# Three gate products' steps taken from behind the last scores and put ahead of the context item's transpositions, in each of six attentions

## The chip, the cores and the metric

The kernel runs on one core of a Trainium2 chip. The metric is the device time of the whole program in microseconds. Everything is in 32-bit floats.

## The reference, cut to what matters

Each of two layers (DEPTH = 2) works on 640 tokens (512 latent tokens in four tiles of 128, and one tile of 128 context tokens). Three attentions run on the same modulated input h, and each has a gate of its own:

```python
ga, gb, gc = jnp.split(jax.nn.sigmoid(h @ w_gate_l + b_gate_l), N_BRANCH, axis=-1)
y = (ga * (oa @ w_br_l[0]) + gb * (ob @ w_br_l[1]) + gc * (oc @ w_br_l[2])) @ w_o_l
```

oa is a differential attention (p0 - lambda * p1, 4 heads), ob a neighbourhood attention (8 heads), oc a grouped-query attention (8 query heads, 2 key heads). Each is softmax(q k^T) v; latent queries read their latent keys and 128 cached keys, context queries read only context keys. A mixture of experts closes the layer. The gate products h @ w_gate do not depend on the attention at all, which is why they can be done at any moment beside it.

## The kernel before, in words

The order of the work is written out by hand for each engine, and engines meet only at semaphores. For layer 0 and then layer 1, the loop `for br in range(3)` runs project, attend and merge for branch 0, 1 and 2; that makes six attentions.

**Items and slots.** `attend(br)` goes through 18 slots. Item 0 is the context tile with all its heads; items 1 to 16 are the pairs (two heads b, latent tile r). In slot s TensorE computes the scores of item s (L1524), then transposes the probabilities of item s-1 (L1587; for item 0 as well; branch 2 has a third group, L1583), then mixes item s-1 with the values (L1602, L1607 for item 0, L1619 and L1624 for the others). Slot 17 has no scores. Between those groups `fill(br, n)` puts n steps of the gate products. The table FILL[br] has three numbers (before, between, after) for each slot:

```python
for s in range(SLOT_COUNT):
    before, between, after = FILL[br][s]
    fill(br, before)
    if s < ITEMS:
        scores(br, s)
    fill(br, between)
    if s:
        for c in range(min(chunks(br, s - 1), 2)):
            transpose_probs(br, s - 1, c)
        fill(br, after // 2)
        if chunks(br, s - 1) == 3:
            transpose_probs(br, s - 1, 2)
        fill(br, after - after // 2)
        mix_values(br, s - 1)
```

**Gate steps.** A branch has 112 steps: four pairs of column blocks (0 to 3), each with seven products of four steps. A step is one matmul of a 128x128 weight with 128x320 tokens (L1248, 320 columns); it leaves two records in the trace. The seven products of a pair are LOW_LOW, CROSS, HIGH_LOW, DOWN, ACROSS, LATE, HIGH_HIGH, in this order, in two accumulation banks by turns. VectorE adds the results together (L2446 for CROSS, L2448 for DOWN, L2450 and L2451 for ACROSS, L2453 for LATE, L2455 for HIGH_HIGH), ScalarE copies LOW_LOW (L2069) and makes the sigmoid of HIGH_LOW, LATE and HIGH_HIGH (L2052). The first step of a product waits for the product two before it to be taken out of the bank: LATE waits for VectorE's addition of DOWN, HIGH_HIGH for those of ACROSS, CROSS of the next pair for that of HIGH_HIGH. CROSS waits besides for the sum of weights that VectorE makes (L2417 and then L2419, `cross_sum`), DOWN and LATE for two more sums (L2421, L2424).

**VectorE's order in slot s.** Maximum of item s (L2540; in branch 1 L2539 first); in branches 1 and 2 the output of a finished unit (L2600, L2602), every fourth slot; additions of the products that are complete by the end of the `between` steps of slot s; up to two sums of weights for the next pair; in branch 0 the output (L2596 and three more) here; `finish(s)`, the normalised probabilities of item s (L2570 to L2578; for item 0 L2551 to L2561), which the transpositions in slot s+1 wait for; additions of the products complete by the end of the `after` steps; in branch 0 the norm of the output (L2332, L2611). In branch 0 no sum of weights is made in slot 2. A sum for pair p+1 is allowed in slot s once ACROSS of pair p is complete by the end of slot s-1.

**ScalarE's order in slot s.** Copies and sigmoids of gate products: those taken straight from a bank that are complete by the end of the `between` steps of slot s, then those of LATE and HIGH_HIGH that are complete by the end of slot s-1; then the copy of the transposed probabilities of item s-1 (L2111), then exp of item s (L2097), for which the next scores wait in branches 0 and 2.

Of the kernel before, what the change touches and what calls it, by code (L numbers as in the profile page):

```python
# [41 lines left out]
TAIL_FILL = ((8,), (), (8, 4))  # L42
UNIT_FILL = 2
FILL = (
    ((0, 6, 0),) + 12 * ((0, 3, 3),) + 4 * ((0, 3, 2),) + ((0, 6, 0),),
    ((4, 6, 0),) + 16 * ((0, 3, 3),) + ((0, 6, 0),),
    ((0, 8, 0),) + 16 * ((0, 3, 2),) + ((0, 4, 0),),
)

PAIRS = 4  # L50
# [3305 lines left out]
```

How the kernel before makes its waits and increments, by code:

```python
            def step(self, ins, s, wait=True):  # L683
                ins.then_inc(s, 1)
                self.n[s.num] = self.n.get(s.num, 0) + 1
                if wait:
                    self.eng.wait_ge(s, self.n[s.num])
# [139 lines left out]
        def scale_power(pool, ch, t):  # L827
            pool.wait_ge(v_lnv, t + 1)
            ch.step(nc.gpsimd.tensor_tensor(lnst[:, t, 15:16], small[:, 32 + t:33 + t], half[:, 0:1], ALU.pow), g_rs)
# [66 lines left out]
        def fetch_early(pool, layer):  # L897
            for n in range(2):
                pool.wait_ge(y_out[n], 16 * stores(layer, NB - 1, n))
            for t in range(EARLY[layer]):
                fetch_last(pool, t)
# [1 line left out]
        def fetch_and_scale(pool, ch, layer):  # L904
            first = EARLY[layer]
            scale_power(pool, ch, 0)
            for n in range(2):
                pool.wait_ge(y_out[n], 16 * stores(layer, NB, n))
            for t in range(first, NT):
                fetch_outputs(pool, t)
                if t - first + 1 < first:
                    scale_power(pool, ch, t - first + 1)
            for t in range(first, NT):
                scale_power(pool, ch, t)
# [8 lines left out]
        def second_outputs(pe, layer, t):  # L924
            pe.wait_ge(y2_last[t], 16 * (layer + 1 if t < EARLY[0] else 1))
            for n in range(2):
                nc.tensor.matmul(own_sum(t)[:, 512 * n:512 * n + 512], ident[:], last_second[t][:, 512 * n:512 * n + 512], start=True, stop=False)
```

## Time and profile before

| | |
|---|---|
| time before, median of 3 runs | 2110.66 us (2109.73 to 2114.98) |
| the profiled execution, time | 2109.55 us |
| its span from the first to the last instruction | 2107.8 us |
| mean granted TensorE clock | 0.984 |
| TensorE matmuls busy | 1989.1 us, 94% of the span |
| VectorE busy | 1336.0 us, 63% |
| ScalarE busy | 507.4 us, 24% |

Busy times of different engines lie beside each other. Of matmuls the ends are modelled, and consecutive ones overlap, so that what counts is when the next one starts. In the rows further down, the number in brackets is the time for which the engine sat idle before the row, with what ended it.

### The profile page before, as it was taken

How to read it: one execution, taken by the hardware profiler on the slowest of the kernel's cores; microseconds unless marked ns; L12 is line 12 of the kernel's file. 1: busy time of each engine (PE TensorE's matmuls, PEld its weight loads, DVE VectorE, ACT ScalarE, POOL GpSimd, SP SyncE). 2: the span in 40 equal slices, each digit the busy share in tenths (PEclk: the TensorE clock that was granted, in tenths of full speed). 3: DMA queues.
4: the chain of work that ended last, by engine and by line, in shares of the span. 5: the costliest groups of instructions: out<-in, count | busy, mean ns of one | idle time of the engine just before them, and what ended most of it. 6: DMA issues, size and time to landing. Idle time of an engine off the chain costs nothing. (4 is left out here: it accounts for less than half of the span.)

```text
span 2107.8 us, 25306 instructions
## 1 busy us (share of the span) xinstructions
PE 1989.1 (94%) x9482; PEld 1162.4 (55%) x9482; DVE 1336.0 (63%) x2111; ACT 507.4 (24%) x991; POOL 215.2 (10%) x250
## 2 busy tenths in 40 slices
PE   7999999999999999699899999999999999969995
PEld 3457756576467744344244676656755676434432
DVE  2747778675466574756444576887735665866664
ACT  2114400142134400122130342003402342012221
POOL 1000020120110000100120002002102000010004
PEclk9999999999999999899999999999999999989998
DMA  7621045511120162789771112562111105248996
GB/s 300 239 113 41 21 166 198 195 56 47 38 83 21 68 248 80 270 339 358 260 274 50 65 41 65 204 230 89 48 64 41 44 21 240 90 152 315 385 360 195
DMA packets 63835, 322.25 MB, mean 153 GB/s; under 512 B 15016, under 2 KB 15472, under 8 KB 35424
## 3 DMA queue, kind: packets, MB, share of 16 engines
q1 hardware_dynamic: 32688, 232.41, 29.3%
q0 software_dynamic: 14288, 58.88, 8.3%
q10 hardware_dynamic: 16736, 29.32, 3.9%
q8 instruction: 77, 1.26, 0.2%
q14 instruction: 46, 0.38, 0.0%
HBM read 286.70 MB, written 27.07 MB: 149 GB/s over the span
## 5 line engine op out<-in xcount | busy, mean ns | idle before, releaser
L1248 PE MATMUL ps<-ring,hT 128*128 128x512 f32 (+1 forms) x960 | 387.0, 558 | 3.7 <-DVE hT L2276 1.8
L1248 PE MATMUL ps<-R,ring 128*128 128x512 f32 (+2 forms) x1152 | 329.9, 437 | 7.1 <-DVE zT L2656 3.2
L1248 PE MATMUL ps<-ring,zT 128*128 128x512 f32 (+2 forms) x992 | 319.2, 601 | 2.0 <-ACT zT L2179 2.0
L1248 PEld LDWEIGHTS ps<-ring,hT 128*128 128x128 f32 x960 | 178.6, 190 | 187.5 <-issue 177.3
L1248 PEld LDWEIGHTS ps<-R,ring 128*128 128x128 f32 x1152 | 186.3, 190 | 129.3 <-issue 92.8
L1248 PE MATMUL ps<-hT,ring 128*128 128x320 f32 x704 | 220.4, 439 | 0.2
L1248 PEld LDWEIGHTS ps<-ring,zT 128*128 128x128 f32 (+2 forms) x992 | 122.1, 157 | 150.0 <-issue 147.2
L2479 DVE SCALAR_TENSOR_TENSOR R<-ring,cs,R 128x2048 f32<-128x2048 f32 x70 | 164.6, 2352 | 3.6 <-DMA ring<-in_wall 1.1
L2111 ACT COPY R<-ps 128x512 f32<-128x512 f32 (+2 forms) x170 | 96.2, 566 | 261.7 <-PE ps L1587 244.4
L1248 PEld LDWEIGHTS ps<-hT,ring 128*128 128x128 f32 x704 | 125.3, 190 | 45.1 <-issue 2.3
L1524 PE MATMUL ps<-R 64*128 64x128 f32 (+2 forms) x992 | 123.2, 374 | 7.4 <-ACT R L1977 2.5
L1524 PEld LDWEIGHTS ps<-R 64*128 64x128 f32 x992 | 92.1, 186 | 40.5 <-ACT R L2097 13.3
L1248 PE MATMUL ps<-ring,R 128*128 128x320 f32 (+3 forms) x304 | 106.7, 530 | 2.9 <-issue 1.9
L2097 ACT ACTIVATE R<-ps,nmax 128x640 f32<-128x640 f32 x128 | 100.5, 790 | 6.3 <-DVE nmax L2540 4.5
L2540 DVE TENSOR_REDUCE nmax<-ps 128x2 f32<-128x1280 f32 x64 | 95.4, 1491 | 3.8 <-PE ps L1524 0.7
L1587 PE MATMUL ps<-ident,R 128*128 128x128 f32 x648 | 87.7, 273 | 8.3 <-DVE R L2561 5.4
L1587 PEld LDWEIGHTS ps<-ident,R 128*128 128x128 f32 x648 | 76.8, 141 | 31.2 <-DVE R L2561 7.4
L2570 DVE RECIPROCAL rinv<-rsum 128x2 f32<-128x2 f32 x96 | 15.9, 166 | 116.2 <-ACT R L2097 115.8
L2655 DVE SCALAR_TENSOR_TENSOR R<-R,ps 128x640 f32<-128x640 f32 x32 | 26.3, 821 | 83.4 <-PE ps L1248 83.0
L1248 PE MATMUL ps<-R 128*128 128x320 f32 (+3 forms) x224 | 77.2, 482 | 0.0
L1069 POOL TENSOR_TENSOR small<-small,half 128x4 f32<-128x4 f32 (+2 forms) x30 | 33.6, 1120 | 402.8 <-DVE small L2326 235.9
L1624 PE MATMUL ps<-R 128*64 128x128 f32 x1024 | 70.0, 279 | 2.0 <-ACT R L2111 2.0
(340 smaller groups left out, 2457.6 us busy)
## 6 DMA issues: line engine op xcount, KB each, us to landing
ring<-in_wall SPq DMA_DIRECT2D x188, 1024.0 KB, 6.4
hT<-in_wall SPq DMA_DIRECT2D x20, 1024.0 KB, 8.1
y_all<-R ACTq DMA_DIRECT2D x27, 512.0 KB, 7.4
R<-in_wall SPq DMA_DIRECT2D x10, 1024.0 KB, 8.9
R<-in_rows POOLq DMA_DIRECT2D x2, 4096.0 KB, 17.3
R<-mrows POOLq DMA_DIRECT2D x16, 512.0 KB, 21.8
R<-in_x ACTq DMA_DIRECT2D x10, 512.0 KB, 8.7
h_rows<-R ACTq DMA_DIRECT2D x10, 512.0 KB, 2.6
```

Source lines behind the costliest of these rows:

```text
L1069: ch.step(nc.gpsimd.tensor_tensor(dst, src, half[:, 0:dst.shape[1]], ALU.pow), g_sq)
L1248: ins = nc.tensor.matmul(out, w, m, start=start, stop=stop, **kw)
L1524: return nc.tensor.matmul(out, QT[lo:lo + 64, b, 128 * r:128 * r + 128], KT[lo:lo + 64, key_slot(br, b), k0:k0 + n], start=True, stop=True)
L1587: last = nc.tensor.transpose(ps[:, 3 + c + k // 4, 128 * (k % 4):128 * (k % 4) + 128], P[:, i % 2, c, 128 * k:128 * k + 128], ident[:])
L1624: last = nc.tensor.matmul(ps[64 * a:64 * a + 64, 5, 128 * r:128 * r + 128], values[:, 64 * vh:64 * vh + 64], PT[:, a, 128 * j:128 * j + 12 ...
L2097: ins = nc.scalar.activation(dst, src, ACT.Exp, bias=nmax[:, n + a:n + a + 1], accum_out=rsum[:, n + a:n + a + 1])
L2111: ch.step(nc.scalar.copy(dst, src), a_pt)
L2479: ins = V_.scalar_tensor_tensor(acc[v], w, c, acc[v], ALU.mult, ALU.add)
L2540: ch.step(V_.tensor_reduce(nmax[:, n:n + 2].unsqueeze(2), src, axis=AX.X, op=ALU.max, negate=True), v_max)
L2570: ch.step(V_.reciprocal(rinv[:, o:o + 2], rsum[:, n:n + 2]), v_rinv)
L2655: ch.step(V_.scalar_tensor_tensor(g, g, 1.0, src, ALU.add, ALU.mult), v_chain)
```

## The change

Slot 1, the second slot, gets three more steps between scores and transpositions in branches 0 and 1, two more in branch 2; slot 17, the last, gets three, three and two fewer. No instruction is added or removed. The steps keep their order among themselves, so every step from slot 1 on is reached three (or two) steps earlier among the attention's other work.

```diff
 FILL = (
-    ((0, 6, 0),) + 12 * ((0, 3, 3),) + 4 * ((0, 3, 2),) + ((0, 6, 0),),
-    ((4, 6, 0),) + 16 * ((0, 3, 3),) + ((0, 6, 0),),
...
+    ((0, 6, 0), (0, 6, 3)) + 11 * ((0, 3, 3),) + 4 * ((0, 3, 2),) + ((0, 3, 0),),
+    ((4, 6, 0), (0, 6, 3)) + 15 * ((0, 3, 3),) + ((0, 3, 0),),
...
```

The third row changes from (0, 8, 0), sixteen times (0, 3, 2), (0, 4, 0) to (0, 8, 0), (0, 5, 2), fifteen times (0, 3, 2), (0, 2, 0). VectorE and ScalarE compute from the same table which additions, sums and sigmoids belong to a slot, so their order changes too.

The first place is TensorE in slots 1 to 3 of the first attention (layer 0, branch 0). R is the area with weights' sums, tokens' differences, queries, keys and probabilities; hT holds the tokens, ring the weights. Before the change, from the scores of item 1 on:

```order
L1524 MATMUL ps<-R 128x128 x2
L1248 MATMUL ps<-R,ring 128x320 x2
L1248 MATMUL ps<-R 128x320
L1587 MATMUL ps<-ident,R 128x128 x4
L1248 MATMUL ps<-R 128x320 x3
L1602 MATMUL ps<-R 128x128 x4
```

And of the changed kernel:

```order
L1524 MATMUL ps<-R 128x128 x2
L1248 MATMUL ps<-R,ring 128x320 x2
L1248 MATMUL ps<-R 128x320 x4
L1587 MATMUL ps<-ident,R 128x128 x4
L1248 MATMUL ps<-hT,ring 128x320 x3
L1602 MATMUL ps<-R 128x128 x4
```

The two steps R,ring are the end of DOWN of pair 0. All four steps of ACROSS (weights and tokens in R) now stand ahead of the transpositions L1587, and three of LATE (hT,ring), which stood in slot 2, stand behind them. Two slots further on, in slot 3, the three steps behind the transpositions were LOW_LOW of pair 1 (hT,ring) and are now CROSS of pair 1 (R,cross_sum):

```order
L1248 MATMUL ps<-hT,ring 128x320 x3
L1587 MATMUL ps<-ident,R 128x128 x5
L1248 MATMUL ps<-R,cross_sum 128x320 x3
L1619 MATMUL ps<-R 128x128 x5
L1634 MATMUL ps<-ident,R 128x128 x4
```

The second place is VectorE in the same slots of the same attention. From the maximum of item 1 to the maximum of item 2, before the change:

```order
L2540 TENSOR_REDUCE nmax<-ps 128x2
L2448 TENSOR_TENSOR zT<-zT,ps 128x320
L2570 RECIPROCAL rinv<-rsum 128x2
L2574 TENSOR_SCALAR ratio<-rinv,rsum,nlam 128x1
L2575 SCALAR_TENSOR_TENSOR R<-R,ratio 128x640
L2450 TENSOR_TENSOR zT<-zT,ps 128x320
L2451 TENSOR_TENSOR zT<-zT,ps 128x320
L2540 TENSOR_REDUCE nmax<-ps 128x2
```

And in the changed kernel, from the maximum of item 2 to the two sums of slot 3:

```order
L2540 TENSOR_REDUCE nmax<-ps 128x2
L2453 TENSOR_TENSOR zT<-zT,ps 128x320
L2596 TENSOR_TENSOR R<-ps,cinv 128x512
L2324 TENSOR_TENSOR R<-R 128x512
L2325 TENSOR_REDUCE small<-R 128x4
L2326 TENSOR_SCALAR small<-small 128x4
L2570 RECIPROCAL rinv<-rsum 128x2
L2574 TENSOR_SCALAR ratio<-rinv,rsum,nlam 128x1
L2575 SCALAR_TENSOR_TENSOR R<-R,ratio 128x640
L2455 TENSOR_TENSOR zT<-zT,ps 128x320
L2332 TENSOR_TENSOR R<-R,small 128x512
L2611 TENSOR_TENSOR R<-R,par 128x512
```

Behind these rows come, as before the change, the maximum of item 3 (L2540) and the sums L2417 and L2419. The additions L2450 and L2451 moved ahead of `finish(1)`, L2448 did not move, and the sums stayed in slot 3.

The third place is ScalarE at the end of the first attention, slots 16 and 17. Before:

```order
L2111 COPY R<-ps 128x640
L2052 ACTIVATE zT<-zT,par 128x320
L2052 ACTIVATE zT<-zT,par 128x640
```

And of the changed kernel:

```order
L2052 ACTIVATE zT<-zT,par 128x320
L2111 COPY R<-ps 128x640
L2052 ACTIVATE zT<-zT,par 128x640
```

The sigmoid of LATE of the last pair moved ahead of the copy of the last item's transposed probabilities.

## Rows read from the trace of the kernel before

**Rows 1.** The page's first part: busy time, share of the span, instructions.

```profile
PE 1989.1 (94%) x9482; PEld 1162.4 (55%) x9482; DVE 1336.0 (63%) x2111; ACT 507.4 (24%) x991; POOL 215.2 (10%) x250
```

**Rows 2.** Groups by line, TensorE: busy, mean ns, idle before with releasers.

```profile
L1587 PE MATMUL ps<-ident,R 128*128 128x128 f32 x648 | 87.7, 273 | 8.3 <-DVE R L2561 5.4 <-DVE R L2558 2.9
```

**Rows 3.** Timeline, TensorE, layer 0, branch 0, slots 1 to 3: start, duration.

```profile
153.96 0.70 PE L1248 MATMUL ps<-R 128*128 128x320 f32 x2
156.11 0.66 PE L1587 MATMUL ps<-ident,R 128*128 128x128 f32 x4 [1.46 <-DVE R L2558]
156.60 1.78 PE L1248 MATMUL ps<-R 128*128 128x320 f32 x6
...
159.39 1.35 PE L1524 MATMUL ps<-R 64*128 64x128 f32 x10
...
169.31 1.78 PE L1248 MATMUL ps<-hT,ring 128*128 128x320 f32 x6
```

**Rows 4.** Timeline, VectorE, the same slots.

```profile
156.09 1.49 DVE L2540 TENSOR_REDUCE nmax<-ps 128x2 f32<-128x1280 f32 x1
157.62 0.49 DVE L2448 TENSOR_TENSOR zT<-zT,ps 128x320 f32<-128x320 f32 x1
...
161.91 1.49 DVE L2540 TENSOR_REDUCE nmax<-ps 128x2 f32<-128x1280 f32 x1
...
172.71 0.17 DVE L2570 RECIPROCAL rinv<-rsum 128x2 f32<-128x2 f32 x1
```

**Rows 5.** Timeline, TensorE, layer 0, branch 0, later slots with waits.

```profile
198.81 1.35 PE L1524 MATMUL ps<-R 64*128 64x128 f32 x10 [0.20 <-ACT R L2097]
...
237.60 1.35 PE L1524 MATMUL ps<-R 64*128 64x128 f32 x10 [0.31 <-ACT R L2097]
...
259.38 0.71 PE L1587 MATMUL ps<-ident,R 128*128 128x128 f32 x5
260.91 1.38 PE L1619 MATMUL ps<-R 128*128 128x128 f32 x10 [0.83 <-ACT R L2111]
```

**Rows 6.** Timeline, VectorE, `finish(16)` of branch 0 and of branch 2.

```profile
257.18 0.89 DVE L2575 SCALAR_TENSOR_TENSOR R<-R,ratio 128x640 f32<-128x640 f32 x1
```

```profile
725.95 1.14 DVE L2578 TENSOR_SCALAR R<-R,rinv 128x640 f32<-128x640 f32 x2
```

**Rows 7.** Timeline, ScalarE, branch 0, slots 12 and 13.

```profile
226.59 0.56 ACT L2052 ACTIVATE zT<-zT,par 128x320 f32<-128x320 f32 x1 [1.10 <-DVE zT L2453]
...
233.84 0.43 ACT L2069 COPY zT<-ps 128x320 f32<-128x320 f32 x1 [2.91 <-PE ps L1248]
234.29 0.83 ACT L2052 ACTIVATE zT<-zT,par 128x640 f32<-128x640 f32 x1
```

**Rows 8.** Timeline, TensorE, layer 0, branch 1.

```profile
408.92 1.09 PE L1587 MATMUL ps<-ident,R 128*128 128x128 f32 x8 [1.43 <-DVE R L2561]
...
416.36 1.24 PE L1248 MATMUL ps<-hT,ring 128*128 128x320 f32 x4
...
500.83 2.42 PE L1248 MATMUL ps<-R,ring 128*128 128x320 f32 x8 [0.66 <-DVE R L2451]
```

**Rows 9.** Timeline, VectorE, layer 0, branch 1, slots 1 and 2.

```profile
410.88 1.23 DVE L2424 TENSOR_TENSOR ring<-ring,cross_sum 128x512 f32<-128x512 f32 x1
412.35 0.17 DVE L2570 RECIPROCAL rinv<-rsum 128x2 f32<-128x2 f32 x1 [0.24 <-ACT R L2097]
...
415.96 0.69 DVE L2602 COPY R<-ps 128x512 f32<-128x512 f32 x1
```

**Rows 10.** Timeline, TensorE, layer 0, branch 2.

```profile
621.72 1.09 PE L1587 MATMUL ps<-ident,R 128*128 128x128 f32 x8 [1.25 <-DVE R L2561]
...
727.84 1.04 PE L1587 MATMUL ps<-ident,R 128*128 128x128 f32 x8
```

**Rows 11.** Timeline, TensorE, after the experts of layer 0.

```profile
1039.29 1.08 PE L938 MATMUL ps<-R 128*32 128x512 f32 x3 [3.28 <-PEq L2983]
```

**Rows 12.** Windows there: length, busy by engine, PEclk, DMA share, GB/s.

```profile
1040.00:1044.00 4.00, 4.00 (x24) 0.98 (x20) 0.47 (x1) 0.00 (x0) 3.30 (x3) 0.50 0.44 128
```

More of the change, by code:

```diff
@@ L44 @@
 FILL = (
-    ((0, 6, 0),) + 12 * ((0, 3, 3),) + 4 * ((0, 3, 2),) + ((0, 6, 0),),
-    ((4, 6, 0),) + 16 * ((0, 3, 3),) + ((0, 6, 0),),
-    ((0, 8, 0),) + 16 * ((0, 3, 2),) + ((0, 4, 0),),
+    ((0, 6, 0), (0, 6, 3)) + 11 * ((0, 3, 3),) + 4 * ((0, 3, 2),) + ((0, 3, 0),),
+    ((4, 6, 0), (0, 6, 3)) + 15 * ((0, 3, 3),) + ((0, 3, 0),),
+    ((0, 8, 0), (0, 5, 2)) + 15 * ((0, 3, 2),) + ((0, 2, 0),),
 )
```

## The prediction

> **What bounds the kernel now.** I read the page first: TensorE's matmuls are busy for 94% of the span, VectorE for 63% [rows 1]. The program is a single stream of matmuls with small holes, so the change can only win or lose holes: the number of steps is the same. The groups by line then say what holes the target has. The transpositions of probabilities waited 8.3 us in all, and all of it for VectorE's last instruction on the context item's probabilities: L2561 (branches 1 and 2) and L2558 (branch 0) [rows 2]. Six attentions share it. So one ceiling is plain: by these rows alone, no more than about 8.3 us plus the time that the pipeline needs to fill again can come from the holes that the change aims at.
>
> Next I went through the timeline of TensorE from slot to slot, to size one hole. In the first attention two records start at 153.96; a record follows the one before by 0.27 us ((1.78 - 0.43) / 5 in a run of six, where 0.43 is the length of one, 0.70 - 0.27), so the next instruction could have started at 153.96 + 0.54 = 154.50. The transpositions start at 156.11 [rows 3]. The stream stood still for 1.61 us. The same sum gives 1.43 + 0.16 = 1.6 in branch 1 [rows 8] and 1.25 + 0.17 = 1.4 in branch 2 [rows 10]. One gate step costs 0.54, three cost 1.62, two 1.08.
>
> **The change, part by part.** Each number here is for one layer; layer 1 repeats layer 0.
>
> *Branch 0, slot 1.* The three added steps fill 154.50 to 156.12, and the transpositions start at 156.11 as before: hole gone, with three more steps done. But what stands behind them is no longer ACROSS, it is LATE, whose first step waits for VectorE to add DOWN. VectorE does so after the maximum of item 1, which it starts only when it is through with the context item, at 156.09. That addition starts at 157.62 and takes 0.49, so it ends at 158.11 [rows 4]. TensorE wants to start LATE where it now starts the six records, at 156.60 [rows 3], and will start at about 158.15. New hole 1.5 us. Removed and added: -1.6 + 1.5 = -0.1. Item 2's scores then start 1.55 later than 159.39, at 160.95.
>
> *Branch 0, slot 3.* The steps behind the transpositions are now CROSS of pair 1, which need `cross_sum`, and VectorE makes it only in slot 3. From the maximum of item 2 to the second sum VectorE worked without a pause from 161.91 to 172.7, that is 10.8 us [rows 4], and the same instructions stand in that stretch after the change, in a slightly other order. It can't start before item 2's scores are done, 160.95 + 1.29 = 162.25 (the engine's start behind its scores, from the 1.35 of the row [rows 3]), so it is through at 173.1; if the exponentials of item 2, which move with TensorE by 1.55, are then waited for, some 0.4 later. TensorE would reach CROSS at 169.31 + 1.55 = 170.85. New hole: 2.2 to 2.7 us; I take 2.6, because the output chain ends close to the exponentials already. This is the largest term.
>
> *Branch 0, slots 7, 13 and 14.* There are small holes now, 0.20 and 0.31 before scores [rows 5], where ScalarE was late because a maximum, or a copy and a sigmoid ahead of its own copy (0.43 and 0.83 [rows 7]), came late. With the new phase these neighbours move. I take -0.7 for them; the ends are 0 and -1.0.
>
> *Branch 0, slot 17.* Now the last transpositions start at 259.38 and the mixing at 260.91 [rows 5]. With three steps fewer TensorE would be there at 257.76. `finish(16)` ends at 257.18 + 0.89 = 258.07 [rows 6], so they start at 258.1: 0.35 of hole. ScalarE now has LATE's sigmoid (0.56 [rows 7]) ahead of its copy, and that waits for an addition behind `finish(16)`: 258.1 + 0.5 + 0.56 = 259.2 against 258.8 for a copy that followed the transpositions at the present distance; 0.35 more. Together +0.7. Branch 0: -0.1 + 2.6 - 0.7 + 0.7 = +2.5.
>
> *Branch 1.* The context hole goes (-1.6), and no LATE stands behind it, because this branch starts from step 0 and ACROSS comes there, whose sigmoid is ready. In slot 2 HIGH_HIGH is the third step behind the transpositions and needs ACROSS added. VectorE: sum L2424 shifts from 410.88 by one addition (0.52) and ends at 412.65, `finish(1)` from 412.35 to 412.65, the maximum to 413.75, its two instructions take 1.98 as those before 410.88 did, the output copy 0.69, then two additions: 417.5 [rows 9]. TensorE wants HIGH_HIGH at 416.36 + 0.54 = 416.9 [rows 8]. Hole +0.6. Slots 6 and 14 have one addition less in the same place: 0.1 together. In slot 13 LOW_LOW of pair 3 is complete only with the last `between` step, and ScalarE does it, LATE and HIGH_HIGH (0.43 + 0.56 + 0.83 [rows 7]) ahead of the copy, which the mixing waits for with some 0.8 to spare: +0.65. At the end the hole of 0.66 before HIGH_HIGH (0.8 from start to start) [rows 8] goes, since HIGH_HIGH starts a slot earlier: -0.8. Branch 1: -1.6 + 0.6 + 0.1 + 0.65 - 0.8 = -1.05.
>
> *Branch 2.* Two steps fill 1.08 of the 1.4: -1.1. In slot 12 a copy and a sigmoid (0.43 + 0.83) come ahead of ScalarE's copy, and here the next scores wait for the exponentials with nothing to spare: +0.6. In slot 17 the transpositions would start at 727.84 - 1.08 = 726.76 [rows 10] and `finish(16)` ends at 727.09 [rows 6]: +0.35. Branch 2: -0.15.
>
> Sum: 2.5 - 1.05 - 0.15 = +1.3 a layer, +2.6 in all. Against the profiled execution (2109.55, span 2107.8) that is 2112.2; the median of the runs shown lies 1.1 above that execution, so 2113.3. Bounds: with slot 3's hole at 2.2, no hole in slots 13 and 12 and -1.0 for the small ones, the layer is -0.65 (2109.4 at the median); with 2.7, 0 and two more holes of 0.6 it is +3.3 (2117.3). DMA plays no part: gate weights are freed a few steps earlier and no queue changes order.
>
> **The rivals.** *The holes close and none come back (0.04).* If VectorE made its additions and `cross_sum` in time, what is left is -1.6 - 1.6 - 1.1 for the context, -0.8 for branch 1's end, -0.7, and +1.05 at the ends: -4.75 a layer, 2101.2. For it speaks that in the present order no product start waits in slots 2 to 16. Against it: the instruction order, which puts DOWN's addition behind the maximum.
>
> *The clock falls in the new hole of slot 3 (0.05).* A wait of 3.28 us after a short burst ended at 1039.29 [rows 11], and the stretch behind it ran at a granted clock of 0.50, 1.2 GHz instead of 2.4 [rows 12], which doubled about 5 us of matmuls, 2.5 us lost. A hole of 2.6 lies between the 1.6 that slot 1 shows now [rows 3] and that one. Twice 2.5 on top gives 2118.3. The Trainium skill, "TensorE: Matmul & The Clock Gate", Part 1, says that idleness brings the clock down to half and sustained work brings it back; it speaks against the change wherever a hole grows, and this trace agrees at 1040.
>
> *More holes of the kind of slots 12 and 13 (0.10).* The place is ScalarE's order: a copy at the end of `between` with two sigmoids behind it. If it costs 0.5 in three more slots of each attention rather than in two of one layer, that is +3 to +4.5 a layer, 2120; it decides from about 3 us a layer on (slower by over 0.3%). Against it: of the 96 slots with scores of latent items only the few named combine a late copy with a pending sigmoid.
>
> *It does nothing measurable (in the forecast).* The terms cancel to under 6.3 us, the 0.3% that a measurement of this kernel can tell.
>
> **How the numbers follow.** Forecast 0.81 (2109 to 2117.3 for it alone), rivals 0.04, 0.05, 0.10. Some of the upper rivals and of the forecast's lower edge end within 0.3% (2104.3 to 2117.0): same 0.83, slower 0.13, faster 0.04. The range that leaves out no more than 2 in 10 is 2107 to 2118.
>
> **What would show it.** In the changed profile L1587 no longer waits for L2558 and waits about 0.3 for L2561 in branch 2 only; L1248 in branch 0 waits twice a layer, some 1.4 for L2448 and 2.5 for L2419; in branch 1 once for L2451, and no more at its end; the groups L2540 and L1524 keep their counts. I am wrong if those two waits are missing, or if the clock row shows a stretch under 1.00 in an attention.

## The result and the profile after

| | before | after |
|---|---|---|
| time, median (lowest to highest), 7 runs each | 2111.05 us (2109.73 to 2114.98) | 2118.64 us (2113.65 to 2124.32) |
| profiled execution, span | 2109.55, 2107.8 us | 2119.34, 2117.5 us |
| mean granted TensorE clock | 0.984 | 0.982 |

The changed kernel takes 1.0033 times as long, with an interval of 1.0017 to 1.0048. That is 7.0 us more (3.6 to 10.1). The forecast was 2113.3 with a range of 2107 to 2118, so the median lies 0.64 above the range. That is less than the interval of the change is wide: on which side of the edge the median came was partly chance, and the account below goes by the traces. The two profiled executions are 9.8 apart.

The page's first part for the changed kernel answers to [rows 1]: the same instructions, with matmuls busy for 4.3 us longer (1993.4 against 1989.1).

```profile
PE 1993.4 (94%) x9482; PEld 1164.7 (55%) x9482; DVE 1333.7 (63%) x2111; ACT 507.4 (24%) x991; POOL 215.7 (10%) x250
```

The groups by line of TensorE follow (busy, mean ns, idle before with releasers). The transpositions L1587 waited 8.3 us for the context item [rows 2] and now wait 1.2. Two groups that had hardly waited before (0.2 and 0.0) now do: 3.0 before the products of hT and ring, of which VectorE's addition L2448 ended 2.8, and 5.4 before the products with `cross_sum`. These add to 8.4. What the change took away at one place came back at two others, and the last group also got slower: a matmul of it takes 473 ns in the mean, where it took 439 before the change and its neighbours take 440.

```profile
L1248 PE MATMUL ps<-hT,ring 128*128 128x320 f32 x704 | 220.7, 440 | 3.0 <-DVE zT L2448 2.8
L1587 PE MATMUL ps<-ident,R 128*128 128x128 f32 x648 | 87.9, 273 | 1.2 <-DVE R L2578 0.4 <-DVE R L2575 0.4 <-DVE R L2561 0.3
L1248 PE MATMUL ps<-R,cross_sum 128*128 128x320 f32 x96 | 32.3, 473 | 5.4 <-DVE cross_sum L2419 5.4
```

The last of these groups before the change:

```profile
L1248 PE MATMUL ps<-R,cross_sum 128*128 128x320 f32 x96 | 29.7, 439 | 0.0
```

TensorE's timeline in layer 0, branch 0, slots 1 to 3, answers to [rows 3]. The transpositions at 156.29 have no bracket any more. The first wait is LATE's, at 158.34, for the addition of DOWN (L2448). The second is the one before CROSS of pair 1, at 173.81, for the second sum of weights (L2419).

```profile
156.29 0.66 PE L1587 MATMUL ps<-ident,R 128*128 128x128 f32 x4
158.34 1.88 PE L1248 MATMUL ps<-hT,ring 128*128 128x320 f32 x6 [1.39 <-DVE zT L2448]
...
161.04 1.35 PE L1524 MATMUL ps<-R 64*128 64x128 f32 x10
...
170.42 0.71 PE L1587 MATMUL ps<-ident,R 128*128 128x128 f32 x5
173.81 3.14 PE L1248 MATMUL ps<-R,cross_sum 128*128 128x320 f32 x6 [2.69 <-DVE cross_sum L2419]
176.75 1.71 PE L1619 MATMUL ps<-R 128*128 128x128 f32 x10
...
178.82 1.35 PE L1524 MATMUL ps<-R 64*128 64x128 f32 x10
```

VectorE's timeline of the same stretch, answering to [rows 4], shows both sources. L2448 stands behind the maximum of item 1 and ends at 158.29, just before LATE. The two sums stand behind the maximum of item 3 and end at 173.67, just before CROSS.

```profile
156.27 1.49 DVE L2540 TENSOR_REDUCE nmax<-ps 128x2 f32<-128x1280 f32 x1
157.80 0.49 DVE L2448 TENSOR_TENSOR zT<-zT,ps 128x320 f32<-128x320 f32 x1
...
170.72 1.49 DVE L2540 TENSOR_REDUCE nmax<-ps 128x2 f32<-128x1280 f32 x1
172.25 0.69 DVE L2417 TENSOR_TENSOR R<-ring 128x512 f32<-128x512 f32 x1
172.98 0.69 DVE L2419 TENSOR_TENSOR cross_sum<-R,ring 128x512 f32<-128x512 f32 x1
```

The rows of the windows are, per stretch: length, then busy time with the number of instructions for TensorE, its weight loads, VectorE, ScalarE and GpSimd, then the granted clock, the share of DMA and GB/s. TensorE is all but idle from 172 to 174. From 174 to 178 the clock is 0.56 and 0.59, that is mostly 1.2 GHz, and then it is back at 1.00. The lost time is 2 x (0.44 + 0.41) = 1.7 us, all of it while matmuls were busy. Six records of one product took 3.14 us where they take 1.8 to 1.9 elsewhere.

```profile
172.00:174.00 2.00, 0.19 (x1) 0.22 (x2) 1.60 (x3) 1.94 (x3) 0.00 (x0) 1.00 0.00 0
174.00:176.00 2.00, 2.00 (x5) 1.34 (x5) 0.86 (x3) 0.97 (x4) 0.00 (x0) 0.56 0.03 8
176.00:178.00 2.00, 2.00 (x10) 1.61 (x10) 0.47 (x1) 0.00 (x0) 0.00 (x0) 0.59 0.00 0
178.00:182.00 4.00, 4.00 (x27) 3.03 (x26) 1.67 (x2) 0.59 (x1) 0.00 (x0) 1.00 0.00 0
```

Layer 1 repeats it. The same wait (2.69) stands before the same product, and the clock is at 0.62 and 0.53 behind it. First the row of the timeline, then the two windows.

```profile
1208.44 3.52 PE L1248 MATMUL ps<-R,cross_sum 128*128 128x320 f32 x6 [2.69 <-DVE cross_sum L2419]
```

```profile
1208.00:1210.00 2.00, 1.55 (x3) 1.16 (x4) 0.56 (x3) 1.60 (x4) 0.00 (x0) 0.62 0.04 8
1210.00:1212.00 2.00, 2.00 (x6) 1.25 (x5) 1.06 (x2) 0.00 (x0) 0.00 (x0) 0.53 0.00 0
```

In branches 1 and 2 TensorE's timeline has four new waits that cost something: HIGH_HIGH in slot 2 of branch 1 (422.23), the mixing of slot 13 (487.23), DOWN of the last pair in slot 14 (492.98), and in branch 2 the first mixing (628.99). A fifth, in slot 12 of branch 2 (702.57), stands between two groups of transpositions. The wait at branch 1's end [rows 8] is gone.

```profile
422.23 0.81 PE L1248 MATMUL ps<-R,ring 128*128 128x320 f32 x2 [0.33 <-DVE R L2451]
...
487.23 0.88 PE L1624 MATMUL ps<-R 128*64 128x128 f32 x12 [0.78 <-ACT R L2111]
...
492.98 0.81 PE L1248 MATMUL ps<-ring 128*128 128x320 f32 x2 [0.47 <-DVE R L2446]
...
628.99 1.09 PE L1607 MATMUL ps<-R 128*64 128x128 f32 x16 [0.47 <-ACT R L2111]
...
702.57 0.44 PE L1583 MATMUL ps<-ident,R 128*128 128x128 f32 x2 [0.64 <-ACT R L2111]
```

**A measure for the attentions.** The whole time of the same kernel varies by 5 to 11 us between executions. In the profiles most of that variation lies outside the attentions: from the start of the last mixing of layer 0 to the first scores of layer 1, code that no kernel here changes, took between 444.9 and 452.1 us. An attention, taken from its first scores (the L1524 row of 16 records) to the start of its last mixing, came out within 0.13 us wherever its code was the same. For branch 0 of layer 0 that is 146.97 to 260.91 [rows 5] = 113.94 before, and 147.15 to 265.75 = 118.60 after. All experiments are read by it, in us:

| kernel | br. 0 | br. 1 | br. 2 | br. 0, layer 1 | br. 1 | br. 2 | sum |
|---|---|---|---|---|---|---|---|
| before | 113.94 | 104.46 | 118.71 | 113.93 | 104.45 | 118.43 | 673.9 |
| after | 118.60 | 104.25 | 119.17 | 118.60 | 104.25 | 118.88 | 683.8 |
| branch 0's row alone | 118.55 | 104.47 | 118.67 | 118.47 | 104.46 | 118.38 | 683.0 |
| branches 1 and 2 alone | 113.93 | 104.25 | 119.13 | 113.94 | 104.25 | 118.83 | 674.3 |
| sums in slot 2 | 115.58 | 104.26 | 119.18 | 115.57 | 104.25 | 118.88 | 677.7 |
| hole filled | 116.85 | 104.26 | 119.16 | 116.87 | 104.26 | 118.89 | 680.3 |
| DOWN added early | 114.62 | 104.25 | 119.17 | 114.63 | 104.26 | 118.87 | 675.8 |
| shift taken back | 115.27 | 104.46 | 118.67 | 115.25 | 104.46 | 118.38 | 676.5 |
| branch 1, new table | 113.92 | 102.11 | 118.68 | 113.93 | 102.11 | 118.38 | 669.1 |
| late sigmoids first | 118.54 | 102.79 | 117.72 | 118.56 | 102.79 | 117.43 | 677.8 |
| best of both | 113.69 | 101.84 | 117.77 | 113.70 | 101.84 | 117.47 | 666.3 |

The sum grew by 9.8 us, and so did the time of the two profiled executions, in which the rest happened to take equally long. The mean over all executions, 7.0 us (3.6 to 10.1), leaves room for 9.8.

### The profile page after: what moved, and what is told of

The parts are those of the page before. It is cut to its first block and busy times, and to the rows that moved or that the text cites. A ratio compares the mean times of both kernels' runs of the same rounds, so it can differ in the third digit from the quotient of the medians.

```text
span 2117.5 us, 25306 instructions
## 1 busy us (share of the span) xinstructions
PE 1993.4 (94%) x9482; PEld 1164.7 (55%) x9482; DVE 1333.7 (63%) x2111; ACT 507.4 (24%) x991; POOL 215.7 (10%) x250
## 5 line engine op out<-in xcount | busy, mean ns | idle before, releaser
L2111 ACT COPY R<-ps 128x512 f32<-128x512 f32 (+2 forms) x170 | 96.2, 566 | 244.6 <-PE ps L1587 221.2
L1524 PE MATMUL ps<-R 64*128 64x128 f32 (+2 forms) x992 | 123.2, 374 | 7.8 <-ACT R L2097 2.7
L1524 PEld LDWEIGHTS ps<-R 64*128 64x128 f32 x992 | 92.1, 186 | 40.7 <-ACT R L2097 13.5
L2540 DVE TENSOR_REDUCE nmax<-ps 128x2 f32<-128x1280 f32 x64 | 95.4, 1491 | 14.7 <-PE ps L1524 11.7
L1587 PEld LDWEIGHTS ps<-ident,R 128*128 128x128 f32 x648 | 76.5, 141 | 24.6 <-DVE R L2561 2.0
L1587 PE MATMUL ps<-ident,R 128*128 128x128 f32 x648 | 87.9, 273 | 1.2 <-DVE R L2578 0.4
```

The costliest lines, as they stand in the source:

```text
L1524: return nc.tensor.matmul(out, QT[lo:lo + 64, b, 128 * r:128 * r + 128], KT[lo:lo + 64, key_slot(br, b), k0:k0 + n], start=True, stop=True)
L1587: last = nc.tensor.transpose(ps[:, 3 + c + k // 4, 128 * (k % 4):128 * (k % 4) + 128], P[:, i % 2, c, 128 * k:128 * k + 128], ident[:])
L2111: ch.step(nc.scalar.copy(dst, src), a_pt)
L2540: ch.step(V_.tensor_reduce(nmax[:, n:n + 2].unsqueeze(2), src, axis=AX.X, op=ALU.max, negate=True), v_max)
```

## The experiments

### Branch 0's row of the table alone

```diff
 FILL = (
-    ((0, 6, 0),) + 12 * ((0, 3, 3),) + 4 * ((0, 3, 2),) + ((0, 6, 0),),
+    ((0, 6, 0), (0, 6, 3)) + 11 * ((0, 3, 3),) + 4 * ((0, 3, 2),) + ((0, 3, 0),),
     ((4, 6, 0),) + 16 * ((0, 3, 3),) + ((0, 6, 0),),
```

> The table of the change for branch 0 alone, branches 1 and 2 as before. Theory: in the profile of the changed kernel branch 0 lost 4.65 us a layer (its merge starts 4.65 later against its first scores), of which 1.4 + 2.7 are two waits for VectorE and 1.7 the half clock behind the second; branches 1 and 2 together cost 0.25 a layer. So this should cost nearly all: 9.3 over the kernel before in a profile, waits of 1.4 and 2.7 in both layers, granted clock under 0.7 behind the second. Rival (the loss comes from the last slots, which all three branches have shortened): about a third of it, some 2.5 to 3 us.

Measured: 2118.91 us (2116.34 to 2121.49, 7 runs) against 2112.27 (26 runs), ratio 1.0037 (1.0024 to 1.0050). The attentions sum to 683.0, which is 9.1 of the 9.8. TensorE's timeline shows the same two waits:

```profile
158.23 1.88 PE L1248 MATMUL ps<-hT,ring 128*128 128x320 f32 x6 [1.39 <-DVE zT L2448]
...
173.70 2.68 PE L1248 MATMUL ps<-R,cross_sum 128*128 128x320 f32 x6 [2.68 <-DVE cross_sum L2419]
```

The windows behind it show the clock at 0.65 and then 0.50:

```profile
174.00:176.00 2.00, 2.00 (x6) 1.38 (x5) 0.96 (x3) 0.86 (x3) 0.00 (x0) 0.65 0.04 8
176.00:178.00 2.00, 2.00 (x10) 1.83 (x9) 0.36 (x1) 0.00 (x0) 0.00 (x0) 0.50 0.00 0
```

So branch 0 makes the change slower, 4.6 us a layer.

### Branches 1 and 2 alone

```diff
 FILL = (
     ((0, 6, 0),) + 12 * ((0, 3, 3),) + 4 * ((0, 3, 2),) + ((0, 6, 0),),
-    ((4, 6, 0),) + 16 * ((0, 3, 3),) + ((0, 6, 0),),
-    ((0, 8, 0),) + 16 * ((0, 3, 2),) + ((0, 4, 0),),
+    ((4, 6, 0), (0, 6, 3)) + 15 * ((0, 3, 3),) + ((0, 3, 0),),
+    ((0, 8, 0), (0, 5, 2)) + 15 * ((0, 3, 2),) + ((0, 2, 0),),
```

> The table of the change for branches 1 and 2, branch 0 as before. Theory: +0.5 in all (-0.2 and +0.45 a layer as read from the two profiles), no difference that the rounds can tell, no granted clock under 1.00 in an attention. Rival of the last slots: two thirds of the loss, +5 to +6.

Measured: 2111.04 (2107.18 to 2115.85, 12 runs), ratio 0.9997 (0.9985 to 1.0009), the sum +0.4. Two of three context holes are gone or all but gone, 1.6 and about 1.1 us each layer, and nothing is left of it. The clock stays at 1.00 in all six attentions.

### The hole of slot 3 filled with useless matmuls

The changed kernel, with five more matmuls just ahead of the wait for the sums. They write into the bank that CROSS then overwrites, so that TensorE is busy while it would wait. What waits for what stays as it is.

```diff
                                         pe.wait_ge(v_part, adds_by(br, p, LOW_LOW))
+                                    if (br, p) == (0, 1):
+                                        for d in range(5):
+                                            nc.tensor.matmul(ps[:, 6, 0:320], ident[:], hT[:, d, 0:320], start=True, stop=True)
                                     pe.wait_ge(g_sum, SUMS * (PAIRS * br + p) + 2)
```

> The changed kernel with five matmuls of 128x320 without use (identity times tokens, 2.7 us, into the bank that CROSS writes next) ahead of the wait for cross_sum in slot 3 of branch 0. TensorE works through the hole, and CROSS starts at the same moment. If the half clock is due to the hole: granted clock 1.00 there, six records of CROSS in 1.9 instead of 3.1 to 3.5, 1.7 us a layer and 3.4 in all faster than the changed kernel. Rival (the clock fell for another reason, or the long records are those of a stream that starts again): no change, or slower by what the five matmuls stick out, up to 0.3 a layer.

Measured: 2117.93 (2113.04 to 2120.85, 8 runs), ratio 1.0027 (1.0013 to 1.0042). Branch 0 takes 116.85 and 116.87, that is 1.75 and 1.73 less than after. TensorE's timeline, in which the file's lines stand three further on:

```profile
172.47 2.86 PE L1484 MATMUL ps<-hT,ident 128*128 128x320 f32 x10
175.22 1.88 PE L1248 MATMUL ps<-R,cross_sum 128*128 128x320 f32 x6
```

CROSS starts 175.22 - 148.66 = 26.56 us after the first scores, and 173.81 - 147.15 = 26.66 in the changed kernel: the fill took its time from the wait. But its six records take 1.88 instead of 3.14. The windows show why, with the clock at 1.00 throughout:

```profile
174.00:176.00 2.00, 2.00 (x8) 1.20 (x8) 1.13 (x2) 1.94 (x5) 0.00 (x0) 1.00 0.00 0
176.00:178.00 2.00, 2.00 (x15) 1.68 (x14) 1.32 (x3) 0.47 (x2) 0.00 (x0) 1.00 0.03 8
```

Nothing but the idle time was changed, so it was the idle time that brought the clock down, and the lowered clock costs 1.7 us a layer on top of the 2.7 of the hole itself. In whole times this is too little to tell; the attentions show it twice.

### The weights' sums in slot 2

The changed kernel without the exception that keeps VectorE from making sums in slot 2 of branch 0.

```diff
-                                if s and (br, s) != (0, 2):
+                                if s:
                                     gate_sums(br, products_by(br, s - 1, 2), MOST_SUMS)
```

> The changed kernel, and VectorE may make the two sums of weights in slot 2 of branch 0 as well, one slot earlier than now. Theory: cross_sum is there before TensorE asks for it, so the wait of 2.69 us for L2419 and the 1.7 us of half clock behind it go in both layers: 2 x 4.4 = 8.8 us faster than the changed kernel, level with the kernel before within 2 us. finish(2) ends 1.1 later (169.8) and the transpositions that need it start at 170.4, so no new wait. Rival: the wait hid another (item 3's exponentials, or the copy ahead of mixing) and only half of it comes back, 4 us.

Measured: 2115.31 (2109.35 to 2120.83, 12 runs), ratio 1.0013 (1.0002 to 1.0024). Branch 0 takes 115.58, so 3.0 less than after, where 4.4 was expected. The wait for L2419 is gone, and the clock stays at 1.00. But TensorE's timeline has two smaller waits in its place. The two sums (0.72 each from start to start) now stand ahead of the output L2596 and of what follows it:

```profile
169.01 1.35 PE L1619 MATMUL ps<-R 128*128 128x128 f32 x10 [0.49 <-DVE R L2596]
...
176.21 1.38 PE L1619 MATMUL ps<-R 128*128 128x128 f32 x10 [0.59 <-ACT R L2111]
```

VectorE's stretch from the maximum of item 2 on is full, and what is put ahead of one consumer makes the next one wait. The second wait, in slot 3, comes from ScalarE's order: its copy of LOW_LOW starts at 173.55, two sigmoids follow at 174.01, and the copy L2111 starts only at 175.46, although the transpositions had started at 173.29. The changed kernel has the same order there, covered by the hole.

### DOWN added before the maximum too

As the last kernel, and VectorE also adds DOWN at the end of slot 0, ahead of the maximum of item 1.

```diff
-                                add_products(br, products_by(br, s, 2))
+                                add_products(br, 4 if (br, s) == (0, 0) else products_by(br, s, 2))
```

> As e3_sum_in_slot_2, and VectorE adds DOWN of pair 0 directly behind the context item's probabilities, ahead of the maximum of item 1 (branch 0). Theory: LATE no longer waits (1.39 before), and what is left of the delay at item 2's scores is the addition itself, 0.5 instead of 1.47, since maximum, exponentials and these scores follow one on the other. From first scores to last mixing, branch 0 takes 114.6 a layer (e3: 115.6, the kernel before: 113.9). Rival (TensorE's own work fills slot 1): no gain against e3.

Measured: one run of 2110.21, span 2108.4; branch 0 takes 114.62 and 114.63, as expected. LATE waits no more, but the next row of TensorE's timeline that waits is the scores of item 2:

```profile
156.89 1.88 PE L1248 MATMUL ps<-hT,ring 128*128 128x320 f32 x6
...
160.17 1.35 PE L1524 MATMUL ps<-R 64*128 64x128 f32 x10 [0.51 <-ACT R L2097]
```

They start 160.17 - 147.23 = 12.94 us after the first scores, against 12.42 before the change (159.39 - 146.97), although both new holes are gone. That is a chain through VectorE and ScalarE: the context item's probabilities, the addition (0.52 from start to start), the maximum of item 1, then its exponentials. The kernel before already runs at the pace of that chain. ScalarE's timeline has the last of the exponentials end there at 159.34, and item 2's scores start at 159.39:

```profile
159.14 0.20 ACT L2097 ACTIVATION_READ_ACCUMULATOR R<-ps,nmax 128x1 f32 x1
```

In slots 2 and 3 it is much the same (exponentials ended at 165.57 and 172.45, scores at 165.77 and 172.58). So the hole can't bring item 2 forward. What it can do is to hold steps, and here it does: three steps (1.62) are done for a delay of 0.52. The gain is lost again behind it. Item 4 starts 27.70 us after the first scores and not 25.61, since slots 2 and 3 have the two waits shown in the last section, and the three steps fewer at the end bring back 0.89 only.

### The shift taken back in slot 2

The kernel before, with the three steps in slot 1 of branch 0 and none `between` in slot 2, so that every later slot stands as before.

```diff
-    ((0, 6, 0),) + 12 * ((0, 3, 3),) + 4 * ((0, 3, 2),) + ((0, 6, 0),),
+    ((0, 6, 0), (0, 6, 3), (0, 3, 0)) + 10 * ((0, 3, 3),) + 4 * ((0, 3, 2),) + ((0, 6, 0),),
```

> The kernel before with three steps more in slot 1 of branch 0 and three fewer behind the transpositions of slot 2; slots 3 to 17 have their old steps, and the last slot its six. Theory (the cost is in which product starts in which slot, not in the two slots that the change names): the wait for DOWN's addition stays at 1.4, none for cross_sum, granted clock 1.00, the stretch from first scores to last mixing 113.9 + 1.3 = 115.2. If the last slot's six steps were what was missed in the changed kernel, it would be more than the changed kernel's 118.6 minus 0.9 only, 117.7.

Measured: one run of 2114.59, span 2112.8; branch 0 takes 115.27 and 115.25, 1.3 more than before. There is no wait for L2419 here, and the clock stays at 1.00; LATE's wait is the same, and what the three steps covered before is open now:

```profile
159.82 1.88 PE L1248 MATMUL ps<-hT,ring 128*128 128x320 f32 x6 [1.39 <-DVE zT L2448]
...
167.06 1.38 PE L1619 MATMUL ps<-R 128*128 128x128 f32 x10 [0.83 <-ACT R L2111]
168.75 1.35 PE L1524 MATMUL ps<-R 64*128 64x128 f32 x10 [0.31 <-ACT R L2097]
```

So branch 0 loses 1.3 us even with the later slots as they were. LATE's wait moves item 2 by 1.47, as in the changed kernel, and slot 2, with three steps fewer, wins back no more than 0.15 (item 3 starts 20.12 us after the first scores and not 18.80), because TensorE waits there for the chain of VectorE and ScalarE. DOWN added early together with steps that are taken from a slot where TensorE sets the pace was not run.

### Branch 1 alone, with the shift mostly taken back

The kernel before, with three steps in slot 1 of branch 1 that are taken from slots 2, 3 and 17, one each; from slot 4 on every step is one step ahead of before, not three.

```diff
-    ((4, 6, 0),) + 16 * ((0, 3, 3),) + ((0, 6, 0),),
+    ((4, 6, 0), (0, 6, 3)) + 2 * ((0, 3, 2),) + 13 * ((0, 3, 3),) + ((0, 5, 0),),
```

> The kernel before with another table for branch 1 alone: three more steps in slot 1, one fewer in slots 2 and 3 behind the transpositions, one fewer in the last. Every product start and every ScalarE copy has been placed against the waits seen so far: the context hole (1.6) and the hole before HIGH_HIGH in slot 17 (0.8) go, and none comes. Branch 1 from first scores to last mixing: 104.46 - 2.4 = 102.05 a layer, 4.8 us in all, ratio 0.9977. Rival (the holes come back elsewhere, as in the changed kernel, where it took 104.25): no gain.

Measured: 2105.62 (2102.22 to 2107.36, 6 runs) against 2111.67 (10 runs), ratio 0.9967 (0.9954 to 0.9979), so it is faster, by 7.0 us (4.4 to 9.7). Branch 1 takes 102.11 in both layers, 2.35 less than before, which explains 4.7 of it and lies within the interval. In TensorE's timeline neither the transpositions of the context item nor HIGH_HIGH's first step in slot 2 waits, and the wait before the last mixing is the one of before:

```profile
410.58 1.07 PE L1587 MATMUL ps<-ident,R 128*128 128x128 f32 x8
...
503.98 0.88 PE L1624 MATMUL ps<-R 128*64 128x128 f32 x12 [0.80 <-ACT R L2111]
```

So here the holes at both ends of branch 1 (1.6 and 0.8) can be had all but whole.

### The sigmoids of added products ahead of the copy

The changed kernel; in each slot ScalarE makes the sigmoids of LATE and HIGH_HIGH, whose input is older, before the copy of LOW_LOW that is complete only with the last `between` step.

```diff
+                        while added[0] < done + n_added:
...
                         while direct[0] < done + n_direct:
...
-                        while added[0] < done + n_added:
...
```

> The changed kernel; ScalarE does the pending sigmoids of LATE and HIGH_HIGH ahead of those copies and sigmoids that wait for the current between steps. Theory: they are ready long before and no longer stand between the copy of LOW_LOW and the copy of the probabilities. Slot 13 of branch 1 loses its 0.85 and slot 12 of branch 2 its 0.89: branch 1 takes 103.4 and branch 2 118.3 (118.0 in layer 1), 3.5 us in all. Rival (the copy comes late for another reason): both stay at 104.25 and 119.2.

Measured: one run of 2115.36, span 2113.6. Branch 0 stays at 118.5; branch 1 takes 102.79 (1.46 less than after), branch 2 takes 117.72 and 117.43 (1.45 less each). ScalarE's timeline of slot 13 in branch 1, changed kernel first:

```profile
484.27 0.43 ACT L2069 COPY R<-ps 128x320 f32<-128x320 f32 x1 [3.10 <-PE ps L1248]
484.73 1.42 ACT L2052 ACTIVATE R<-R,par 128x320 f32<-128x320 f32 x2
486.19 0.99 ACT L2111 COPY R<-ps 128x384 f32<-128x384 f32 x2
```

And in this kernel, where L2078 is the copy L2069, L2110 the copy L2111 and L2454 the addition L2455:

```profile
484.87 0.83 ACT L2052 ACTIVATE R<-R,par 128x640 f32<-128x640 f32 x1 [1.20 <-DVE R L2454]
486.18 0.42 ACT L2078 COPY R<-ps 128x320 f32<-128x320 f32 x1 [0.48 <-PE ps L1248]
486.63 0.99 ACT L2110 COPY R<-ps 128x384 f32<-128x384 f32 x2
```

In the changed kernel ScalarE sits idle for 3.10 us before L2069, waiting for a product that TensorE is about to finish. The two sigmoids, the later of which had its input 1.4 us before (L2455 ended at 482.88), stand behind it, and L2111 behind them. With the order turned, 1.4 us of sigmoids go into the idle time. More came back in branch 1 than the 0.85 expected: the wait for L2446 in slot 14 had the same cause, since late exponentials make `finish(13)` late, and with it the maximum of item 14 and the addition behind it.

### The best of both

Branch 0 as before, branch 1 as above, branch 2 as in the change, and the sigmoids first.

```diff
 FILL = (
     ((0, 6, 0),) + 12 * ((0, 3, 3),) + 4 * ((0, 3, 2),) + ((0, 6, 0),),
-    ((4, 6, 0),) + 16 * ((0, 3, 3),) + ((0, 6, 0),),
-    ((0, 8, 0),) + 16 * ((0, 3, 2),) + ((0, 4, 0),),
+    ((4, 6, 0), (0, 6, 3)) + 2 * ((0, 3, 2),) + 13 * ((0, 3, 3),) + ((0, 5, 0),),
+    ((0, 8, 0), (0, 5, 2)) + 15 * ((0, 3, 2),) + ((0, 2, 0),),
```

> What the runs point to: branch 0 with its old table, branch 1 with the table of e11_branch1_new_table, branch 2 with the changed table, and ScalarE's pending sigmoids ahead of the copies as in e12_late_sigmoids_first. From first scores to last mixing: branch 0 113.7 (slot 13's late copy goes, 0.25), branch 1 102.1, branch 2 117.7 and 117.4 in layer 1. Sum over both layers 666.8 against 673.9 before: 7.2 us faster, ratio 0.9966, and no granted clock under 1.00 in an attention. Rival (the sigmoids in front delay HIGH_LOW's sigmoid, which ACROSS waits for, in the two branches with another table): the sum stays at e11's 669.2, 0.9977.

Measured: 2102.6 (2099.13 to 2112.37, 12 runs) against 2111.14 (17 runs), ratio 0.9964 (0.9953 to 0.9975). The attentions sum to 666.3, 7.6 less than before, and the ratio gives 7.6 as well. The clock stays at 1.00 in all six. The rival (a sum of 669.2) is out. This kernel is faster than both the kernel before and the changed one.

## Why the prediction was right or wrong

**The step that failed** is the clock behind the new hole of slot 3: the forecast's sum has no term for it, and the rival that has it, "The clock falls in the new hole of slot 3", was given 0.05. The mechanism of that rival was laid out, with the right place and the right length of hole, and it came true in both layers. The forecast wrote "A hole of 2.6 lies between the 1.6 that slot 1 shows now [rows 3] and that one" (of 3.28) and then, with no row in between, treated it like the short one. It behaved like the long one. The trace of the kernel before had two more waits that could have been set beside it: 2.10 at 990.41, with the clock at 1.00 behind it, and 3.27 at 2078.13, with 0.66 and 0.50 in the four microseconds behind it. They point both ways, and not to 0.05. The fall cost 1.73 a layer and not the 2.5 of that rival, by the kernel with the filled hole: busy matmuls ran at half speed for some 3.5 us, where 5 had been read from 1039 on [rows 11, 12]. The sign that it named for being wrong, "if the clock row shows a stretch under 1.00 in an attention", is there. The Trainium skill's page "TensorE: Matmul & The Clock Gate", Part 1, has the rule that idleness halves the clock; the traces agree with it at both places (0.56 behind 173.81, 0.50 behind 1039.29).

**Branch 0, term by term,** from the starts of scores relative to the first ones. Item 2 starts 1.47 later (forecast 1.55), and the wait for L2448 is 1.39 (1.5). Item 4 starts 6.06 later, 31.67 instead of 25.61: 4.6 more, which is the hole (2.69, or 2.87 from start to start; forecast 2.6) and 1.73 for the clock. From there to item 16 it wins 0.51 (forecast 0.7), and from item 16 to the last mixing 0.89 (1.62 for three steps fewer, less 0.7, so 0.92). The sum is 1.47 + 2.87 + 1.73 - 0.51 - 0.89 = +4.67 against +2.5. Without the clock it would be +2.94.

**Branch 1** came out at -0.21 against -1.05. Slot 2's wait was right (0.59 against 0.6). Slots 3 to 6 cost 0.16. Slot 13 was mis-sized: 0.85 against 0.65. Slot 14, for which 0.05 had been taken, cost 0.74. The forecast counted there "one addition less in the same place" and did not follow the late copy of slot 13 into the next slot. Behind it branch 1 wins 2.55, where 2.42 was forecast (1.62 and 0.8).

**Branch 2** came out at +0.46 against -0.15. Slot 12 cost 0.89 and not 0.6. The first mixing waits 0.47 for ScalarE's copy, which moves item 2 by 0.54; this had no term. It is the same pattern that the forecast named for slots 12 and 13, a copy of LOW_LOW at the end of `between` with pending sigmoids behind it. In slot 1 it was missed, though that is one of the 96 slots that the forecast had counted. Waits that vanished in between give 0.34 back, and the end 0.63 (forecast 1.1 - 0.35). The reordered sigmoids remove both waits: item 2 then starts at 14.35, as in the kernel before.

**The other rivals.** "The holes close and none come back" was rightly given little. "More holes of the kind of slots 12 and 13" came true in part, one more slot and one cascade, worth 0.54 + 0.74 a layer. "It does nothing measurable" failed, since the interval of the ratio lies above 1. The mean error of 3.6 us a layer is 1.73 for the clock, 0.84 and 0.61 for branches 1 and 2, and 0.4 for the rest of branch 0: 1.3 was forecast and 4.9 came. The clock is the largest single term, but neither it nor the others would have taken the forecast out of its range alone: 2113.3 and twice 1.73 is 2116.8, and with twice the other 1.88 it is 2117.1.

**What stays open.** Why the parts outside the attentions differ by up to 7 us between executions of unchanged code was not tried. For branch 0 no row of the table was found that comes out ahead; only two new ones were run. One takes the steps from the last slot, where 0.89 of 1.62 us came back, the other from slot 2, where next to nothing did.

## What to carry to other kernels

A hole in a stream that is ordered by hand is often the slack of the other engines: filling it brings everything behind it forward, to where the inputs are not yet made. Price a shift by walking each later consumer that has its first instruction earlier (here the first step of each product, and each copy or sigmoid that shares a slot with one), not just the hole. Where steps are moved in, take them from near slots and not from the far end, if the far phase is good (it won 2.35 us in branch 1), but from slots where the stream itself sets the pace: taken from slot 2 of branch 0, where another chain does, they won 0.15. And price every new hole for the clock as well: when the trace has holes near its length, read the clock behind all of them, and give the fall an even chance, not a small one, as long as they don't settle it.

## What the runs showed of the hardware that was not expected

A hole of 2.69 us in the midst of busy matmuls brought the granted clock down to half (1.2 GHz) in six places out of six: in both layers of the changed kernel, of the kernel with branch 0's row alone, and of the one with the sigmoids first. Waits of 1.39 (158.34) and of 1.46 [rows 3] left it at 1.00.

In between, the length alone doesn't decide. The same instruction among the experts of layer 0, L1813, waited 2.10 us in the kernel before, and the clock stayed at 1.00. In the best kernel it waited 1.99, a little less, and the clock fell, to 0.69 in the window shown and 0.50 in the next. For each kernel, first the row of TensorE's timeline, then the window:

```profile
990.41 1.09 PE L1813 MATMUL ps<-ident,zT 128*128 128x128 f32 x8 [2.10 <-DMA zT<-h_rows,idx]
```

```profile
990.00:992.00 2.00, 1.59 (x10) 1.32 (x11) 1.72 (x9) 0.42 (x1) 0.58 (x1) 1.00 1.03 432
```

```profile
988.41 1.68 PE L1813 MATMUL ps<-ident,zT 128*128 128x128 f32 x8 [1.99 <-DMA zT<-h_rows,idx]
```

```profile
988.00:990.00 2.00, 1.59 (x9) 1.59 (x10) 1.75 (x8) 0.00 (x0) 0.49 (x1) 0.69 1.03 395
```

Longer is not decisive either: a wait of 3.10 us in the kernel with branch 0's row alone (1053.72) left the clock at 1.00. What decides is not settled by these traces.

The fall doesn't always come with the first matmul behind the hole. In the kernel with the sigmoids first, the product starts at 175.83, and the window to 177 still has a clock of 1.00; the two behind it have 0.54 and 0.61:

```profile
175.00:177.00 2.00, 1.17 (x5) 0.89 (x6) 1.53 (x4) 0.97 (x4) 0.00 (x0) 1.00 0.04 8
177.00:179.00 2.00, 2.00 (x9) 1.65 (x8) 0.47 (x1) 0.00 (x0) 0.00 (x0) 0.54 0.00 0
179.00:181.00 2.00, 2.00 (x12) 1.83 (x13) 0.00 (x0) 0.03 (x1) 0.00 (x0) 0.61 0.00 0
```

The loss is the same all the same: 2 x (0.46 + 0.39) = 1.7 us, and branch 0 takes 118.5 to 118.6 in all three kernels. Filling such a hole with useless matmuls won back the 1.7 us, and nothing of the hole itself.
